# Low-key rotary score passes as paired 64-row matmuls at the end of the scores, and queries of the next pair moved forward on ScalarE and VectorE

### Which function is being tuned?

```python
D_MODEL, SEQ = 2048, 512
MLA_HEADS, MLA_NOPE, MLA_ROPE, MLA_V = 16, 128, 64, 128

def mla_mixer(x, w_in, q_norm, kv_norm, w_uq, w_ukv, w_o):
    ...
    q_rope = apply_rope(q_rope, cos[:, None, :], sin[:, None, :])
    k_rope = apply_rope(k_rope, cos, sin)
    k_rope = jnp.broadcast_to(k_rope[:, :, None, :], (B, S, MLA_HEADS, MLA_ROPE))
    q = jnp.concatenate([q_nope, q_rope], axis=-1).transpose(0, 2, 1, 3)
    k = jnp.concatenate([k_nope, k_rope], axis=-1).transpose(0, 2, 1, 3)
    v = v.transpose(0, 2, 1, 3)
    o = causal_softmax_attention(q, k, v, (MLA_NOPE + MLA_ROPE) ** -0.5)
    return o.reshape(B, S, MLA_HEADS * MLA_V) @ w_o
```

### What does the change do?

The pass against the low rotary key leaves `scores`. It becomes a function of its own, run after the scores of both heads: matmuls of 64 rows, the two heads in turn, one in the upper and one in the lower half of the rows, into the banks of their heads. `kr_lo` loses its zero half. Both heads are signalled as scored at the end of that function. On ScalarE the next pair's query copies stand ahead of the exponentials of head 0 and of head 1, and on VectorE the first low query part stands ahead of the second maxima and the second one ahead of the second normalisation.

```diff
-        kr_hi, kr_lo = sb("kr_hi", [P, S], f32r), sb("kr_lo", [P, 2, S], f32r)
-        place[0] += 2 * KB
+        kr_hi, kr_lo = sb("kr_hi", [P, S], f32r), sb("kr_lo", [P, S], f32r)
+        place[0] += 4 * KB
...
 # ScalarE, attention
+                if ahead:
+                    query(pair + 1, 0)
                 exps(pair, 0)
                 if ahead:
-                    query(pair + 1, 0)
+                    query(pair + 1, 1)
                 exps(pair, 1)
                 if ahead:
-                    query(pair + 1, 1)
                     rope_query(pair + 1, stream)
...
 # VectorE, before the attention
-            for h in range(2):
-                last = dve.memset(kr_lo[64 - 64 * h:128 - 64 * h, h, :].bitcast(f32), 0.0)
-            last.then_inc(ones_made, 1)
...
             def key_rope_lo():
                 dve.wait_ge(rope_hi, 1)
-                dve.wait_ge(ones_made, 2)
-                for half, h in zip(halves, range(2)):
-                    last = dve.tensor_tensor(kr_lo[half, h, :], rot[half, :], kr_hi[half, :].bitcast(f32), ALU.subtract)
-                last.then_inc(rope_split, 1)
+                dve.tensor_tensor(kr_lo[:, :], rot[:, :], kr_hi[:, :].bitcast(f32), ALU.subtract).then_inc(rope_split, 1)
...
 # VectorE, attention
                 maxima(pair, 0)
+                if ahead:
+                    query(pair + 1, 0)
                 maxima(pair, 1)
                 normalise(pair, 0)
                 if ahead:
-                    query(pair + 1, 0)
+                    query(pair + 1, 1)
                 else:
                     head_parts_lo(pair - 1)
                 normalise(pair, 1)
                 if ahead:
-                    query(pair + 1, 1)
                     if behind:
                         head_parts_lo(pair - 1)
                     rope_query(pair + 1)
...
 # TensorE
+            def score_block(h, t):
+                return score_bank(h)[:, SCORE_AT[t]:SCORE_AT[t] + P * (t + 1)]
+
             def scores(pair, h):
...
-                    dst = score_bank(h)[:, SCORE_AT[t]:SCORE_AT[t] + P * (t + 1)]
-                    product(dst, q_hi[:, h, q], q_lo[:, h, q], k_hi[:, h, keys], k_lo[:, h, keys], True, False)
-
-                    pe.matmul(dst, qr[:, h, q], kr_hi[:, keys], start=False, stop=False)
-
-                    last = pe.matmul(dst, qr[:, h, q], kr_lo[:, h, keys], start=False, stop=True)
-                last.then_inc(scored, 1)
+                    product(score_block(h, t), q_hi[:, h, q], q_lo[:, h, q], k_hi[:, h, keys], k_lo[:, h, keys], t != 2, False, t == 2)
+
+                    pe.matmul(score_block(h, t), qr[:, h, q], kr_hi[:, keys], start=False, stop=False,
+                              skip_group_check=t == 2)
+
+            def score_lows():
+                for t in range(TT):
+                    q, keys = slice(P * t, P * t + P), slice(0, P * (t + 1))
+                    for half, h in zip(halves, range(2)):
+                        last = pe.matmul(score_block(h, t), qr[half, h, q], kr_lo[half, keys], start=False, stop=True,
+                                         skip_group_check=t == 2, tile_position=(64 * h, 0))
+                        if t == TT - 1:
+                            last.then_inc(scored, 1)
...
             def attention(pair, ahead):
                 scores(pair, 0)
                 scores(pair, 1)
+                score_lows()
```

### What does the profiler show before the change?

How to read it: one execution, slowest core, us unless ns; L and a number is a source line. 1 busy time by engine, 2 the same in 40 slices (tenths; PEclk the granted TensorE clock), 3 DMA queues, 4 the chain that set the end, 5 groups by cost and what they waited for, 6 DMA issues and landing times.

```text
span 1807.3 us, 26399 instructions
## 1 busy us (share of the span) xinstructions
PE 1784.9 (99%) x9996; PEld 1560.8 (86%) x9996; DVE 1536.6 (85%) x1865; ACT 944.2 (52%) x1191; POOL 181.3 (10%) x100
## 2 busy tenths in 40 slices
PE   9999999999999999999999999999999999999997
PEld 7888988978889999999999999988888888888886
DVE  4167777699999999999999999899989999989986
ACT  5256666553456666666666666643333334333342
POOL 3353323000020000000000000000011111100003
PEclk9999999999999999999999999999999999999999
DMA  6222433598224765566556656688465474754832
GB/s 236 82 102 90 135 119 119 202 351 304 92 88 171 232 214 193 186 206 214 178 194 211 205 174 205 241 308 325 154 266 202 188 281 157 279 195 164 311 117 93
DMA packets 131734, 351.77 MB, mean 195 GB/s; under 512 B 7632, under 2 KB 80208, under 8 KB 113232
## 3 DMA queue, kind: packets, MB, share of 16 engines
q1 hardware_dynamic: 57264, 275.67, 41.1%
q10 hardware_dynamic: 74400, 75.26, 13.4%
HBM read 268.59 MB, written 82.31 MB: 194 GB/s over the span
## 4 chain that ended last, share of the span: by engine, by line
PE 92%; DVE 5%; DMA 1%; issue 1%; ACT 1%; ACTq 0%; DVEq 0%; SPq 0%
PE bank L2183 24%; PE bank L2187 24%; PE bank L2188 24%; PE bank L2507 12%; PE bank L2511 6%; DVE w_lo L1549 1%; PE bank L2353 1%; DMA o_b<-out_weights 1%; PE bank L2345 0%; PE bank L2343 0%; DVE small L1504 0%; DMA first_raw<-weights 0%; DVE small L1659 0%; DVE up_both L1755 0%; DVE o_lo L1541 0%
## 5 line engine op out<-in xcount | busy, mean ns | idle before, releaser
L1264 ACT ACTIVATE w_hi<-d_b 128x1024 fp32r<-128x1024 f32 x180 | 189.4, 1060 | 299.0 <-PE bank L2188 239.4
L2183 PE MATMUL bank<-w_hi,down_act 128*128 128x512 f32 x864 | 336.6, 390 | 0.4 <-issue 0.4
L2188 PE MATMUL bank<-w_hi,down_act 128*128 128x512 f32 x864 | 336.2, 389 | 0.0
L2187 PE MATMUL bank<-w_lo,down_act 128*128 128x512 f32 x864 | 336.2, 389 | 0.0
L2507 PE MATMUL bank<-up_both,w_hi 128*128 128x512 f32 x896 | 321.1, 397 | 0.0
L2183 PE MATMUL bank<-up_both,w_hi 128*128 128x256 f32 x912 | 258.2, 283 | 0.6 <-issue 0.4
L2187 PE MATMUL bank<-up_both,w_hi 128*128 128x256 f32 x912 | 258.0, 283 | 0.0
L2188 PE MATMUL bank<-up_both,w_lo 128*128 128x256 f32 x912 | 257.9, 283 | 0.0
L1919 DVE TENSOR_TENSOR w_lo<-d_b,w_hi 128x1024 fp32r<-128x1024 f32 x180 | 214.7, 1226 | 23.9 <-ACT w_hi L1264 23.9
L2511 PE MATMUL bank<-up_both,w_lo 128*128 128x256 f32 x896 | 233.3, 281 | 0.0
L1768 DVE TENSOR_TENSOR w_lo<-up_b,w_hi 128x1024 fp32r<-128x1024 f32 x180 | 216.9, 1218 | 10.3 <-ACT w_hi L1009 10.3
(11 more groups left out here) (225 smaller groups left out, 3236.5 us busy)
## 6 DMA issues: line engine op xcount, KB each, us to landing
up_b<-up_weights SPq DMA_DIRECT2D x128, 512.0 KB, 4.4
d_b<-down_weights SPq DMA_DIRECT2D x64, 1024.0 KB, 5.2
down_act<-acts_kept SPq DMA_DIRECT2D x56, 1024.0 KB, 5.0
acts_kept<-h_hi ACTq DMA_DIRECT2D x32, 896.0 KB, 4.2
acts_kept<-h_lo ACTq DMA_DIRECT2D x32, 896.0 KB, 5.5
raw<-weights SPq DMA_DIRECT2D x46, 512.0 KB, 3.2
o_b<-out_weights SPq DMA_DIRECT2D x16, 1024.0 KB, 7.7
o_act<-o_kept SPq DMA_DIRECT2D x13, 1024.0 KB, 9.1
```

Of the source, the lines that this page charges most:

```text
L1264: act.activation(w_hi[:, DOWN_SLOT[n], :], source[:, ab, :], ACT.Copy).then_inc(down_hi, 1)
L2183: first_pass = pe.matmul(out_, a_hi, b_hi, start=start, stop=False, skip_group_check=more)
L2187: pe.matmul(out_, a_hi, b_lo, start=False, stop=False, skip_group_check=more)
L2188: return pe.matmul(out_, a_lo, b_hi, start=False, stop=stop, skip_group_check=more)
```

### What were the times without the change?

| | before |
|---|---|
| median of three runs, us (lowest to highest) | 1810.43 (1809.18 to 1813.21) |
| the profiled execution's own time, us | 1809.06 |
| its span in the profile, us | 1807.3 |
| TensorE busy | 1784.9 us, 99% of the span |
| VectorE busy | 1536.6 us, 85% |
| ScalarE busy | 944.2 us, 52% |
| granted TensorE clock over the span | 0.998 of full speed |
| chain that ended last, by engine | PE 92%, DVE 5% |

### Did it help?

The edit cost 0.74% of the run time.

| | before | after |
|---|---|---|
| median, us (runs) | 1809.86 (6) | 1822.99 (6) |
| lowest to highest, us | 1809.18 to 1813.21 | 1822.31 to 1826.41 |
| ratio of the times, 95% interval | 1 | 1.0074 (1.0064 to 1.0084) |
| the profiled execution's own time, us | 1809.06 | 1826.41 |
| its span in the profile, us | 1807.3 | 1824.6 |

The account below looks back on a forecast made before the run. The prediction took TensorE to bound the attention. Five pairs at +1.2 to +1.5 us, two at -0.5 and the last at +1.9 gave about +7 us, 1817.5 us, range 1809 to 1822 us.

Parts of the forecast that it names:

- its head start: VectorE: head 0's maxima used to run under head 1's scores; now both maxima start only after the low passes.
- the forecast of slower: Whole kernel: slower was given 0.68, within 0.2% 0.20, faster by over 0.2% 0.12.
- the late signal: Both maxima start after the low passes, putting another maxima, 2.53 us, in VectorE's chain to the rotation's first step.
- the wait for the query's copy: Added to VectorE's chain before the rotation: raises the new wait of about 1.7 us to 2.
- the saving: Low-key passes: side-by-side 64-row matmuls save half of 1.15 us, 0.58 a pair, 4.6 in all, or anything down to nothing.
- The wait: TensorE's second key product waits for the rotation: about 1.7 us, or 2, new in each of pairs 1 to 5.
- GpSimd's collision on the heads' low parts: VectorE's low parts of the heads were taken to stay at 3.95 us in pairs 1 to 5, 2.02 in pair 6.
- In pair 0 a gain of 0.5 us: Pair 0 has no new wait, so it is one of two pairs at -0.5 us.
- The strongest way to a faster time: Heads' low parts also take about 2 us in the loop; seven pairs gain 0.5 us: 1808 or a little under.
- The last pair: Transposes follow directly and one maxima is exposed: +1.9 us (2.53 - 0.58).
- The sum: Five pairs at +1.2 to +1.5 us, two at -0.5, the last at +1.9: about +7 us.

### Why the direction was right and the size wrong

The main cause: VectorE's work between the scores and the rotation, which TensorE's second key product waits for, no longer fits under TensorE's own work there. Before, one head's maxima ran under the other head's scores, and the second mask began 0.20 us after the next query product had started; now it begins 4.30 us after it, the rotation's first step 14.66 instead of 11.49 us after it, and the key product, due after 13.0 us, starts at 15.4. TensorE, which had no wait inside pairs 1 to 6, loses some 2.05 us in each of pairs 1 to 5, and the last pair is 2.32 us longer. Set out by pair that is 0.09 + 5 x 2.05 - 0.11 + 2.32 = 12.6 us of the 13.1 measured.

A stretched instruction is part of that chain. GpSimd's subtraction for the streamed weights (2.4 us) made the VectorE instruction of the chain that it fell on some 2 us longer: before the change the low parts of the previous pair's heads (3.95 instead of 2.02 us), after it the normalisation of head 1 (3.46 instead of 1.28). The chain had room for it before, and has none now. In pair 6, where it does not fall on the chain, the changed kernel has no wait and is 0.11 us faster than before.

Either part of the change is enough for the loss, and they overlap instead of adding. With the new order alone (low passes untouched, head 0 signalled early) the kernel took 1821.7 us: VectorE idled 3.92 us for the query's high copy before it could turn to the second maxima. With that one low part put back behind the second maxima it still took 1817.8 us, because ScalarE, waiting for TensorE to make the query, held back the first head's exponentials for 3.78 us after their maxima were ready. With the late low passes alone (old order) it took 1823.2 us: TensorE waited some 1.66 us for the first low query part in each of pairs 0 to 6. With both it is 1823.0. That the chain on VectorE sets the pairs is shown by shortening it in two ways: with the previous heads' low parts moved out of it, pairs 2 to 5 fell from 33.85 to 32.35 us (the whole only to 1821.5, since a late store made pair 6 some 5.8 us longer); with GpSimd's instruction moved off the normalisation they fell to 32.76 us, and the whole to 1816.1.

Point by point:

- The prediction said that VectorE loses its head start and that TensorE waits for the rotation in pairs 1 to 5, and not in pairs 0 and 6. That was right, and so was the forecast of slower. But it gave the late signal (both heads scored only after the low passes) as the only reason; the reordering was not priced at all, except for the wait for the query's copy, and alone it costs 12 us.
- The term that failed most is the saving, put at 0.58 us a pair on the assumption that paired 64-row matmuls halve the low passes. They do overlap: the eight passes take 0.84 us, where eight passes of 128 rows at the same place take 1.27. Yet entering them costs 0.08 us (0.31 from the last 128-row score matmul to the first low pass, where 0.23 is usual) and leaving them 0.11 (0.34 instead of 0.23). Beside the same late passes with 128 rows the pairs are 0.23 us shorter, and pair 6, free of the long waits, is 0.11 us shorter than before; what lies between the two is not shown. Over the seven pairs ahead of the last that is some 3.3 us of the forecast that were not there.
- The Trainium skill, "TensorEngine Tiling (Array Packing)", section Tiling Modes, says that a change of tiling mode drains the engine. The 0.08 and 0.11 us agree with a small price at each change; the trace does not show what that time was spent on.
- The wait was put at 1.7 to 2.0 us and came to 2.15: 0.05 and 0.57 us later starts of the two transposes of the probabilities, 1.53 us of the key product. The prediction left GpSimd's collision on the heads' low parts; it moved to the normalisation, so that the second transposes wait too.
- In pair 0 a gain of 0.5 us was expected, and it took 0.09 us more. TensorE waits 0.23 and 0.61 us there for the normalised probabilities, where it had waited 0.67 us for a low query part.
- The strongest way to a faster time was that the heads' low parts would take about 2 us in the loop as well. They do, 2.01 us in each of pairs 1 to 5, and nothing was gained, because the same GpSimd instruction stretched the normalisation instead. The condition named one victim of the collision and not the collision.
- The last pair was put at +1.9 us, one maxima exposed (2.53) less the saving (0.58), and measured +2.32. The transposes wait 2.31 us there for the normalised probabilities, since both maxima stand ahead of them; before it was 0.16. Behind that wait the granted clock fell (0.66 from 380 to 385 us, matmuls 0.43 us apart). With the late low passes alone the last pair had the same program and the same wait at a clock of 1.00, and was 1.92 us longer than before. So some 0.4 us are the clock, and the sum of 1.9 was met by luck: 2.15 us more waiting less 0.23, both smaller than forecast. With the new order alone, which leaves the last pair untouched, it took 20.13 us (before 20.14), so this term belongs to the late signal alone.
- The sum has a slip that changes little: 1.7 to 2.0 less 0.58 is 1.1 to 1.4 us a pair, not 1.2 to 1.5. The forecast of about +7 us was short by the saving that was not there (some 3.3 us), by waits of 0.15 to 0.45 us more than forecast in each of five pairs, and by the last pair's 0.4; about 0.5 us of the 13.1 lie outside the pairs and are not explained here. The range ended at 1822 us, 1 us too low. The prediction allowed that the saving might be nothing; with its own waits of 1.7 to 2.0 us and the 2.53 us of the last pair that gives 1821.5 to 1823 us, which the range did not cover.

### What carries over to other kernels?

A step that waits for another engine's future work must not be put ahead of one whose inputs are there: the query copies ahead of the exponentials held these back for 3.78 us, and the low query part ahead of the second maxima idled VectorE for 3.92 us. When a signal is given later to make matmuls cheaper, add up the consumer's chain to the next point where the producer waits for it, with every stretched instruction in it; here a saving of 0.1 to 0.2 us a pair stood against 2 us of waits. And when a collision of two engines is part of the chain, ask which instruction will meet it after the shift, not whether the one that met it before gets shorter.

### What did the runs show of the hardware?

- A 2.4 us GpSimd instruction that reads two tiles of on-chip memory stretched three VectorE instructions that overlapped it, all with their data in that memory: the heads' low parts before the change (3.95 instead of 2.02 us), the normalisation after it (3.46 instead of 1.28), and the rotation's second step when GpSimd's instruction was moved later (2.56 instead of 0.68). VectorE's mask, which reads the score bank, took 0.70 us with and without such an instruction beside it (before the change, GpSimd from 259.63 to 262.04 us, the mask at 261.19). The Trainium skill, "SBUF — State Buffer", section Who interferes with whom, says that a VectorE instruction with two inputs in that memory contends with a GpSimd instruction that reads it, over a port pair that is an exclusive lock. The traces of the low parts and of the rotation's step, which have two such inputs, agree: after GpSimd's end they run on for 1.88 and 0.55 us, nearly their whole undisturbed time of 2.02 and 0.68. The normalisation shows the same: of its four instructions the last began 0.01 us after GpSimd's and took 2.67 us instead of 0.48.
- Two 64-row matmuls in different halves of the rows overlapped, but the gain of eight of them was 0.43 us of 1.27, and 0.23 us of it stayed against 128-row passes at the same place.
- A wait of TensorE of 2.31 us in the last pair was followed by the lower clock level in the profile of the changed kernel (granted clock 0.66 from 380 to 385 us), and not in that of the late low passes alone (1.00 from 376 to 381 us). That stretch made the pair some 0.4 us longer.
